# Decoded sequences' attention: cached pages as the stationary operand, four query or probability columns streaming

## What was changed

The page is now the stationary operand and the queries, or the probabilities, stream: eight products for each page still, each with 128 stationary and 4 streaming columns. Nothing is filled with zeros, so `queries_apart` and the `pz` loop of VectorE are gone. The scores come out with keys in partitions; VectorE copies them out of bank 6 (128x512) and four products with the identity turn them while the forget-gate sums are added. The results of the values come out as `ya` wants them, so the copies and the transposes at the end are gone.

```diff
-        def queries_apart(b):
-            if b >= 2:
-                dve.wait_ge(sem("sT_done"), NPG * (b - 1))
-            nc.vector.tensor_tensor(
-                qz[:, b % 2, :].rearrange("p (h g q) -> p h g q", h=H, g=H),
-                qa[:, :, TP + b * TS:TP + (b + 1) * TS].unsqueeze(1).to_broadcast([P, H, H, TS]),
-                one_hot[:, :, :].unsqueeze(3).to_broadcast([P, H, H, TS]), ALU.mult).then_inc(sem("qz_ready"), 1)
...
         dve.wait_ge(sem("lf_past_loaded"), 16 * NB * NPG)
-        dve.wait_ge(sem("sT_done"), NB * NPG)
...
         last.then_inc(sem("nl_ready"), 1)
+        dve.wait_ge(sem("sT_done"), NB * NPG)
+        nc.vector.tensor_copy(PTs[:, :], ps[:, 6, :]).then_inc(sem("sT_ready"), 1)
         dve.wait_ge(sem("sT_done"), NB * NPG + 1)
         nc.vector.tensor_copy(STn[:, :], ps[0:SM, 7, 0:256]).then_inc(sem("sT_ready"), 1)
...
-        for p in range(NB * NPG):
...
-            nc.vector.tensor_tensor(
-                pz[:, p % 4, :].rearrange("p (h b q) -> p h b q", h=H, b=NB),
...
         dve.wait_ge(sem("sample_pv"), NB * NPG)
-        for half in range(2):
-            nc.vector.tensor_copy(out_rows[:, half * 512:(half + 1) * 512], ps[0:SM, 2 + half, :]).then_inc(sem("out_rows_ready"), 1)
-        dve.wait_ge(sem("sample_oT"), 1)
-        nc.vector.tensor_copy(ya[:, :, TP:T], ps[:, 1, 0:256].rearrange("p (h s) -> p h s", h=H)).then_inc(
+        nc.vector.tensor_copy(ya[:, :, TP:T], ps[:, 2, 0:256].rearrange("p (h s) -> p h s", h=H)).then_inc(
             sem("ya_ready"), 1)
...
-            r, col = b % 4 * SM, b // 4 * 256 + c * P
             for h in range(H):
-                ins = mm(ps[r:r + SM, 6, col:col + P], qz[:, b % 2, h * SM:(h + 1) * SM],
-                         kpT[:, p % 2, h * HD:(h + 1) * HD], start=b < 4 and c == 0 and h == 0,
-                         stop=True, skip_group_check=True)
+                col = c * 256 + b * SM + h * TS
+                ins = mm(ps[:, 6, col:col + TS], kpT[:, p % 2, h * HD:(h + 1) * HD],
+                         qa[:, h, TP + b * TS:TP + (b + 1) * TS], start=True, stop=True)
...
+        pe.wait_ge(sem("sT_ready"), 1)
         for g2 in range(2):
...
+            mm(o0, PTs[:, g2 * P:(g2 + 1) * P], ident[:, :], start=g2 == 0, stop=True, skip_group_check=True)
             mm(o0, nl_past[:, 0, r], upper[:, :], **add)
+            mm(o1, PTs[:, 256 + g2 * P:256 + (g2 + 1) * P], ident[:, :], **add)
             mm(o1, nl_past[:, 0, r], ones[:, :], **add)
             mm(o1, nl_past[:, 1, r], upper[:, :], **add)
...
         for h in range(H):
-            mm(ps[0:SM, 2 + h // 4, h % 4 * HD:(h % 4 + 1) * HD], PTn[:, h * SM:(h + 1) * SM],
-               vn[0:SM, 2, h * HD:(h + 1) * HD], start=h % 4 == 0, stop=True, skip_group_check=True)
+            mm(ps[:, 2, h * SM:(h + 1) * SM], vn[0:SM, 2, h * HD:(h + 1) * HD], PTn[:, h * SM:(h + 1) * SM],
+               start=h == 0, stop=True, skip_group_check=True)
         for p in range(NB * NPG):
...
             for h in range(H):
-                ins = mm(ps[0:SM, 2 + h // 4, h % 4 * HD:(h % 4 + 1) * HD], pz[:, p % 4, h * SM:(h + 1) * SM],
-                         v_page[p % VRING][:, h * HD:(h + 1) * HD], **add)
+                col = c * 256 + b * SM + h * TS
+                ins = mm(ps[:, 2, h * SM + b * TS:h * SM + (b + 1) * TS], v_page[p % VRING][:, h * HD:(h + 1) * HD],
+                         PTs[:, col:col + TS], **add)
             ins.then_inc(sem("sample_pv"), 1)
-        for h in range(H):
-            pe.wait_ge(sem("out_rows_ready"), 1 + h // 4)
-            ins = tr(ps[:, 1, h * SM:(h + 1) * SM], out_rows[:, h * HD:(h + 1) * HD], ident[0:SM, 0:SM])
-        ins.then_inc(sem("sample_oT"), 1)
```

More of the change, by code:

```diff
@@ L208, in build @@
                 Sm, PT = p_("Sm", [P, 2, 384]), p_("PT", [P, 2, 384])
-            qz = nl_past
-            pz, out_rows = kpT[:, 0, :].rearrange("p (r n) -> p r n", r=4), kpT[0:SM, 1, :]
             flat = [x[:, :, :].rearrange("p h t -> p (h t)") for x in (qa, ka)]
@@ L982, in keys_copy @@
             nc.vector.tensor_copy(kpT[:, p % 2, 512:1024], ps[:, 7, :]).then_inc(sem("kpT_hi"), 1)
-        def queries_apart(b):
-            if b >= 2:
-                dve.wait_ge(sem("sT_done"), NPG * (b - 1))
-            nc.vector.tensor_tensor(
-                qz[:, b % 2, :].rearrange("p (h g q) -> p h g q", h=H, g=H),
-                qa[:, :, TP + b * TS:TP + (b + 1) * TS].unsqueeze(1).to_broadcast([P, H, H, TS]),
-                one_hot[:, :, :].unsqueeze(3).to_broadcast([P, H, H, TS]), ALU.mult).then_inc(sem("qz_ready"), 1)
         dve.wait_ge(sem("qk_normed"), 2 * H)
-        queries_apart(0)
         s_mask(0)
@@ L997, in _ @@
             p_norm(h)
-            if h + 1 < NB:
-                queries_apart(h + 1)
             keys_copy(2 * h)
@@ L1030, in _ @@
                                     ALU.mult).then_inc(sem("sample_p"), 1)
-        dve.wait_ge(sem("sample_pT_ready"), 2)
-        for p in range(NB * NPG):
-            b, c = p // NPG, p % NPG
-            if p >= 4:
-                dve.wait_ge(sem("sample_pv"), p - 3)
-            nc.vector.tensor_tensor(
-                pz[:, p % 4, :].rearrange("p (h b q) -> p h b q", h=H, b=NB),
-                PTs[:, c * 256 + b * SM:c * 256 + (b + 1) * SM].rearrange("p (h q) -> p h q", h=H).unsqueeze(2)
-                .to_broadcast([P, H, NB, TS]),
-                one_hot[:, b, :].unsqueeze(1).unsqueeze(3).to_broadcast([P, H, NB, TS]), ALU.mult).then_inc(sem("pz_ready"), 1)
         dve.wait_ge(sem("sample_pv"), NB * NPG)
-        for half in range(2):
-            nc.vector.tensor_copy(out_rows[:, half * 512:(half + 1) * 512], ps[0:SM, 2 + half, :]).then_inc(sem("out_rows_ready"), 1)
-        dve.wait_ge(sem("sample_oT"), 1)
-        nc.vector.tensor_copy(ya[:, :, TP:T], ps[:, 1, 0:256].rearrange("p (h s) -> p h s", h=H)).then_inc(
+        nc.vector.tensor_copy(ya[:, :, TP:T], ps[:, 2, 0:256].rearrange("p (h s) -> p h s", h=H)).then_inc(
             sem("ya_ready"), 1)
@@ L1426, in page_scores @@
             pe.wait_ge(sem("kpT_hi"), p + 1)
-            pe.wait_ge(sem("qz_ready"), b + 1)
-            r, col = b % 4 * SM, b // 4 * 256 + c * P
             for h in range(H):
-                ins = mm(ps[r:r + SM, 6, col:col + P], qz[:, b % 2, h * SM:(h + 1) * SM],
-                         kpT[:, p % 2, h * HD:(h + 1) * HD], start=b < 4 and c == 0 and h == 0,
-                         stop=True, skip_group_check=True)
+                col = c * 256 + b * SM + h * TS
+                ins = mm(ps[:, 6, col:col + TS], kpT[:, p % 2, h * HD:(h + 1) * HD],
+                         qa[:, h, TP + b * TS:TP + (b + 1) * TS], start=True, stop=True)
             ins.then_inc(sem("sT_done"), 1)
@@ L1459, in _ @@
             o0, o1 = ps[:, 6, g2 * 256:g2 * 256 + P], ps[:, 6, g2 * 256 + P:(g2 + 1) * 256]
+            mm(o0, PTs[:, g2 * P:(g2 + 1) * P], ident[:, :], start=g2 == 0, stop=True, skip_group_check=True)
             mm(o0, nl_past[:, 0, r], upper[:, :], **add)
+            mm(o1, PTs[:, 256 + g2 * P:256 + (g2 + 1) * P], ident[:, :], **add)
             mm(o1, nl_past[:, 0, r], ones[:, :], **add)
             mm(o1, nl_past[:, 1, r], upper[:, :], **add)
-        pe.wait_ge(sem("sT_ready"), 1)
+        pe.wait_ge(sem("sT_ready"), 2)
         for g2 in range(2):
@@ L1481, in _ @@
         for h in range(H):
-            mm(ps[0:SM, 2 + h // 4, h % 4 * HD:(h % 4 + 1) * HD], PTn[:, h * SM:(h + 1) * SM],
-               vn[0:SM, 2, h * HD:(h + 1) * HD], start=h % 4 == 0, stop=True, skip_group_check=True)
+            mm(ps[:, 2, h * SM:(h + 1) * SM], vn[0:SM, 2, h * HD:(h + 1) * HD], PTn[:, h * SM:(h + 1) * SM],
+               start=h == 0, stop=True, skip_group_check=True)
         for p in range(NB * NPG):
+            b, c = p // NPG, p % NPG
             pe.wait_ge(sem(f"v_loaded{p % VRING}"), 16 * (p // VRING + 1))
-            pe.wait_ge(sem("pz_ready"), p + 1)
             for h in range(H):
-                ins = mm(ps[0:SM, 2 + h // 4, h % 4 * HD:(h % 4 + 1) * HD], pz[:, p % 4, h * SM:(h + 1) * SM],
-                         v_page[p % VRING][:, h * HD:(h + 1) * HD], **add)
+                col = c * 256 + b * SM + h * TS
+                ins = mm(ps[:, 2, h * SM + b * TS:h * SM + (b + 1) * TS], v_page[p % VRING][:, h * HD:(h + 1) * HD],
+                         PTs[:, col:col + TS], **add)
             ins.then_inc(sem("sample_pv"), 1)
-        for h in range(H):
-            pe.wait_ge(sem("out_rows_ready"), 1 + h // 4)
-            ins = tr(ps[:, 1, h * SM:(h + 1) * SM], out_rows[:, h * HD:(h + 1) * HD], ident[0:SM, 0:SM])
-        ins.then_inc(sem("sample_oT"), 1)
         gi_ = lambda t, n=P: G[0:n, t, 2 * H:3 * H]
```

## What the kernel has to compute

```python
def _fox_sample(q, k, v, logf, k_past, v_past, lf_past):
    c_all = jnp.cumsum(jnp.concatenate([lf_past, logf], axis=1), axis=1)
    c_past, c_new = c_all[:, :P] per head, c_all[:, P:] per head
    s_past = jnp.einsum('bqhd,bkhd->bhqk', q, k_past) * ATTN_SCALE
    s_past = s_past + c_new[:, :, :, None] - c_past[:, :, None, :]
    s_new = jnp.einsum('bqhd,bkhd->bhqk', q, k) * ATTN_SCALE
    s_new = where(tri, s_new + c_new[:, :, :, None] - c_new[:, :, None, :], -inf)
    p = jax.nn.softmax(jnp.concatenate([s_past, s_new], axis=-1), axis=-1)
    return (jnp.einsum('bhqk,bkhd->bqhd', p[..., :P], v_past)
            + jnp.einsum('bhqk,bkhd->bqhd', p[..., P:], v))
```

## The kernel as it stood

| | |
|---|---|
| time, median of 3 runs | 2539.82 us |
| span of the profiled execution | 2540.0 us |
| TensorE busy, matmul / weight load | 2423.9 us (95%) / 2348.2 us (92%) |
| VectorE busy | 1197.0 us (47%) |
| ScalarE busy | 905.7 us (36%) |
| chain that ended last | PE 91%, DVE 6%, ACT 1%, issue 1%, DMA 1% |
| page scores (L1431) | 1100.0 to 1167.2 us of the span, mixed with other work |
| page values (L1488) | 1183.3 to 1212.6 us of the span |

### Profiler output for the unedited kernel

One profiled execution on the slowest core, in us unless ns is written; L12 is line 12 of the kernel. 1 busy time (PEld: TensorE's weight loads), 2 busy tenths in 40 slices (PEclk: granted clock), 3 DMA queues, 4 the chain that ended last, 5 costly groups with the idle time before them and its releaser, 6 DMA issues.

```text
span 2540.0 us, 47708 instructions
## 1 busy us (share of the span) xinstructions
PE 2423.9 (95%) x17636; PEld 2348.2 (92%) x17636; DVE 1197.0 (47%) x1664; ACT 905.7 (36%) x1139; POOL 83.7 (3%) x96
## 2 busy tenths in 40 slices
PE   5999999999999989898899897989999999999997
PEld 4999999999999989778899875979999999999997
DVE  5444544344454464543347665454444444444543
ACT  3444433333343433321234323344444333333432
POOL 1000000000000000000000241000000000000000
PEclk9999999999999999989999887989999999999998
DMA  3555555555555535434255441435555444555553
GB/s 108 166 165 165 165 166 165 164 166 165 166 167 166 166 117 165 159 102 158 89 165 165 130 115 39 166 108 158 165 165 166 164 164 162 167 165 162 169 172 127
DMA packets 172981, 383.79 MB, mean 151 GB/s; under 512 B 18629, under 2 KB 44333, under 8 KB 172285
## 3 DMA queue, kind: packets, MB, share of 16 engines
q1 hardware_dynamic: 170144, 374.94, 46.8%
q0 software_dynamic: 2432, 5.57, 0.7%
q10 hardware_dynamic: 336, 2.36, 0.2%
HBM read 373.09 MB, written 9.70 MB: 151 GB/s over the span
## 4 chain that ended last, share of the span: by engine, by line
PE 91%; DVE 6%; ACT 1%; issue 1%; DMA 1%; POOL 0%; SPq 0%; ACTq 0%; DVEq 0%; POOLq 0%
PE ps L1259 27%; PE ps L1257 27%; PE ps L1258 27%; PE ps L1431 1%; PE ps L1283 1%; PE ps L1488 1%; DVE xt L811 1%; PE ps L1594 1%; DMA w_raw<-in_w_up 1%; PE ps L1585 1%; DVE w_lo L766 1%; PE ps L1292 1%; PE ps L1299 1%; PE ps L1418 1%; DVE x_lo L801 0%
## 5 line engine op out<-in xcount | busy, mean ns | idle before, releaser
L766 DVE TENSOR_TENSOR w_lo<-w_raw,w_hi 128x1024 fp32r<-128x1024 f32 x674 | 795.6, 1222 | 1109.8 <-ACT w_hi L544 1109.8
L544 ACT CAST w_hi<-w_raw 128x1024 fp32r<-128x1024 f32 x674 | 673.9, 1047 | 1294.5 <-PE ps L1259 1279.9
L1257 PE MATMUL ps<-x_hi,w_hi 128*128 128x288 f32 (+1 forms) x2752 | 817.6, 297 | 19.2 <-DVE x_lo L801 14.7
L1259 PE MATMUL ps<-x_hi,w_lo 128*128 128x288 f32 (+1 forms) x2752 | 819.3, 298 | 0.0
L1258 PE MATMUL ps<-x_lo,w_hi 128*128 128x288 f32 (+1 forms) x2752 | 805.9, 293 | 0.0
L1257 PEld LDWEIGHTS ps<-x_hi,w_hi 128*128 128x128 f32 x2752 | 520.4, 189 | 20.2 <-issue 20.2
L1258 PEld LDWEIGHTS ps<-x_lo,w_hi 128*128 128x128 f32 x2752 | 528.4, 192 | 0.0
L1259 PEld LDWEIGHTS ps<-x_hi,w_lo 128*128 128x128 f32 x2752 | 518.8, 189 | 0.0
L1257 PE MATMUL ps<-hid_hi,w_hi 128*128 (+1 forms) x1376 | 407.6, 296 | 1.5 <-DVE X L867 1.5
L1258 PE MATMUL ps<-hid_lo,w_hi 128*128 (+1 forms) x1376 | 406.2, 295 | 0.0
L1259 PE MATMUL ps<-hid_hi,w_lo 128*128 (+1 forms) x1376 | 405.0, 294 | 0.0
(11 more groups left out here) (405 smaller groups left out, 1595.7 us busy)
## 6 DMA issues: line engine op xcount, KB each, us to landing
w_raw<-in_w_down SPq DMA_DIRECT2D x178, 512.0 KB
w_raw<-in_w_gate SPq DMA_DIRECT2D x320, 256.0 KB
w_raw<-in_w_up SPq DMA_DIRECT2D x320, 256.0 KB
w_raw<-in_w_in SPq DMA_DIRECT2D x112, 512.0 KB
w_raw<-in_w_out SPq DMA_DIRECT2D x32, 512.0 KB
page<-in_cache_k SPq DMA_DIRECT2D x16, 512.0 KB, 3.4
w_raw<-in_w_gate SPq DMA_DIRECT2D x32, 192.0 KB
w_raw<-in_w_up SPq DMA_DIRECT2D x32, 192.0 KB
```

What stands on the lines that cost most here:

```text
L544: nc.scalar.copy(w_hi[:, slot, :], w_raw[:, slot, :]).then_inc(w_hi_ready, 1)
L766: nc.vector.tensor_tensor(w_lo[:, slot, :], w_raw[:, slot, :], w_hi[:, slot, :].bitcast(F32), ALU.subtract).then_inc(w_lo_ready, 1)
L1257: mm(out, hi, x_hi[:, k, :], start=first and pair == 0 and s == slots[0], stop=False)
L1259: ins = mm(out, lo, x_hi[:, k, :], start=False, stop=last and pair == 1 and s == slots[-1])
```

## On the chip

Change in run time: +2.2%.

The kernel after takes 2597.3 us (median of 4 runs, 2596.18 to 2598.77) against 2539.93 us before (median of 4 runs, 2538.85 to 2544.42): ratio 1.022, 95% interval 1.0207 to 1.0233. It is slower by 57 us. The profiled execution spans 2595.5 us where that of before spans 2540.0.

What follows compares the result with a forecast made beforehand. TensorE was taken to bound the kernel, through page scores and page values. At unchanged clock the sum was 2539.7 us; some 27 us for values at half clock gave 2567 us, range 2538 to 2595.

Steps and rivals of the forecast that it cites:

- the weight load sets the pace: Page scores and values: a product takes about 0.22 us despite fewer streaming columns, 28.2 us per stage at full clock.
- the throttle sees 4 streaming columns as too little work: Page values: clock stays at half, each product takes 0.44 us, 56.3 us in all, some 27 us more.
- The page scores are mixed with full transposes and prompt products and should mostly keep their clock: Page scores: no slowing in the likeliest case; were their products slowed as well, up to another 28 us.
- what leaves the chain at the end and what comes onto it cancel: Chain: 1.29 us of copies and 0.44 us of transposes leave; a 0.69 us copy and 0.9 us of products join.
- VectorE's zero-filling lies beside the chain: VectorE, beside TensorE's chain through page scores and page values: dropping the zero-filling frees nothing.

## Review

### Why the direction was right and the size half of it

- **The main cause: in this kernel products that stream 4 columns do not hold TensorE's granted clock up.** It falls from 1.00 to 0.50 (2.4 to 1.2 GHz) although the engine's records follow one another without a gap, and each product then takes about twice as long: the values cost 25.4 us more, the scores with the work mixed into them 27.5 us more. With 128 columns streaming past the same stationary pages, in the same order of work, the kernel took 2542.22 us instead of 2597.3 us, 1.0002 times the kernel before.

- **That the weight load sets the pace, so that fewer streaming columns buy nothing: right within about 0.3 us a page.** Where the clock was at 1.00, the eight products of a page, 128 columns stationary, took 1.7 to 1.9 us with 4 columns streaming and 1.98 or 2.02 us with 128; the old form, 32 and 128, took 1.86 to 1.91 us. So even at full clock a 32-fold cut in streamed columns bought about 0.3 us in 2 at most. It is the load and not a fixed price of a product: with 32 columns streaming over 32 rows a product took 0.22 us with 128 stationary columns (L1438, clock 1.00) and 0.11 us with 8 (L1477, even at 0.50). The Trainium skill, "TensorE: Matmul & The Clock Gate", section "LDWEIGHTS (loading the stationary operand)", gives a load's time as columns / 1.2 ns, whatever the rows, by which 128 columns take an estimated 107 ns. The trace agrees at full clock in the pace, 1.72 us for 16 loads, one every 108 ns, though the record of a load lasts 186 to 192 ns there and overlaps the next; at half clock it shows 54.70 us for 256, one every 214 ns, which the formula doesn't give.

- **That the throttle sees 4 streaming columns as too little work, so that the values stay at half clock, some 27 us more: right, measured +25.4 us** (29.3 to 54.7 us, at 0.50 from end to end). Each product took 54.70 / 128 = 0.43 us against the 0.44 us assumed. With 16 products of 384 streaming columns put in ahead of them, so that they began at 1.00, the clock still fell back between 4 and 8 us later, and they took 49.94 us: the softmax's pause before them is not the reason.

- **"The page scores are mixed with full transposes and prompt products and should mostly keep their clock": the step that failed.** This term was set at 0 and measured +27.5 us (74.6 to 102.1), half of the loss. The full-width work between two pages' scores was not enough: in the profiled execution 9 of 16 pages' scores ran at half clock for all or most of their length, and the transposes and prompt products beside them were slowed too, eight transposes from 0.93 to 1.71 us. The forecast gave 2567 us as the likeliest case and 2595 us as the upper end of its range, for page products that all run at half clock, another 28 us. The time, 2597.3 us, lies 2 us above that end, but that it came so near is luck. By the pieces of the chain the page products themselves grew by only 11.5 us (31.5 to 43.0); the transposes and prompt products beside them, which no term of the forecast prices, grew by 18.7 us, and the rest of the chain there shrank by 2.7. Why the clock rises for some pages and not for others stays open.

- **That what leaves the chain at the end and what comes onto it cancel, -1.7 + 1.6 us: nearly right, +1.0 us.** The copy of 128x512 and four products made the forget-gate and softmax stretch 1.6 us longer, as summed. Behind the values only 0.6 us of the 1.7 us came back, because the small products that follow, off the chain before, stand on it at half clock: 4.1 us from 1268.25 us. With 128 columns streaming in the values alone, so that the clock is at 1.00 there, they leave the chain, and this stretch is 10.3 us against 12.0 before: the whole 1.7 us.

- **That VectorE's zero-filling lies beside the chain, so that dropping it frees nothing: right.** None of the zero-filling operations stands on the chain of before through the attention, and with the change in place and the streams kept at 128 columns the time equals that of before within its interval.

- **Clock and activity.** The Trainium skill, same page, section "What's actually happening", says that "activity releases the throttle" and that the gate is set by how busy the engine has been recently. The traces agree only if busy is not read as the busy time of the records: that was 26.50 us of 26.50 in the first half of the values, at 0.50. What separates the two cases in these runs is the number of columns that stream. How many would suffice was not tried.

### What to carry to other kernels

Where the weight load sets the pace, as it did here, turning a product so that fewer columns stream saves next to nothing, and it can cost the clock: look for a stretch with TensorE fully busy and the granted clock at 0.50. Before such a swap, ask what the engine will do as streaming work, not whether it will be idle, and count the neighbours on the same engine, which slow down with it: here they lost more than the narrow products of their stage, 18.7 against 11.5 us. A stage that is mixed with heavy work can fall too; give it the same slow case as the pure one, with the neighbours in its price.

### What the runs showed of the hardware that was not expected

- The granted clock fell in the midst of uninterrupted records: 1.00 in 1136.0 to 1139.0 us, 0.58 in the next microsecond, 0.50 in 1141.0 to 1156.0 us, TensorE busy for the whole of all three.
- The clock level of a mixed stage is not the same from one profiled execution to another. The same scores, streaming 4 columns, took 102.1 us in that of the kernel after, 112.7 us in that of the kernel with only the values widened, and 113.9 us in that with the products of 384 columns ahead of the values. The times of the second of these ran from 2571.84 to 2591.66 us; the four runs of the kernel after lay within 2.6 us. What sets the difference is not known.
